# One of the three second-key matrices that VectorE builds for each gate-matrix batch moves to GpSimd

## The chip, the core and the metric

The kernel runs on one core of a Trainium2 chip. The metric is the device time of one execution in microseconds (us). An engine reaches data in SBUF (on-chip memory, 128 partitions) or PSUM (where TensorE writes); GpSimd's queue here otherwise only issues gathers (indirect DMAs that fetch table rows by index).

## What is computed

A hybrid encoder block over 1,024 tokens of width 1,024, in float32: two attention branches, gating, and then an expert layer. The change lies in the expert layer:

```python
def peer_ffn(xn, wq, subkeys, u_tab, v_tab):
    # top-16 of 128 keys on each side, top-16 of the pairs
    e_idx = i1 * 128 + i2                 # one of 128*128 experts, 8 heads x 16 per token
    gates = softmax(top_s)
    u = take(u_tab, e_idx);  a = einsum('cd,chkd->chk', x, u)
    w = gates * gelu(a)
    v = take(v_tab, e_idx);  out = einsum('chk,chkd->cd', w, v)
```

Each token picks 128 experts (8 heads of 16), each named by a first and a second key of 128.

## The kernel before

The 1,024 tokens are 8 tiles of 128, worked off in groups of 1, 2, 2 and 3 tiles (`SIZES`). For each group a front part runs: projections, attention, gating, and the search for the experts. The expert layer itself is done in two ways.

**The first five tiles** (the slotted ones) gather. For every expert slot m of 640, GpSimd fetches 128 rows of `peer_u` into one of five `ubuf` and, 20 slots later in the order (`LAG`), 128 rows of `peer_v` into one of five `vbuf` (`gather`, L1648 to L1660; 512 KB each). A gather waits until VectorE is done with the row block that stood in its buffer five slots ago. VectorE makes a dot product (`dot`, L1579) and adds a weighted row (`add_row`, L1594). These slots are spread over the later front parts and the last stage by the table `SLOTS`: 275 of them stand beside the fronts, none in the gate-matrix stage, the rest beside the block stage.

**The last three tiles** (`DENSE`) read the whole of both tables once. First, the *gate-matrix stage* turns each token's 128 (first key, second key, gate) triples into a 128x128 matrix of gates: with a one-hot matrix of the first keys, `e1`, and one of the second keys scaled by the gates, `e2`, the product of the two on TensorE is the matrix. `NBATCH` is 96 batches of `TB` = 4 tokens. For each batch q

- VectorE makes all four `e1` matrices in one TENSOR_TENSOR (L1559) and three of the four `e2` matrices, one TENSOR_SCALAR each (L1562): compare the row 0..127 (`iota`) with a token's key, then multiply by its gate;
- ScalarE makes the fourth `e2` in two steps, a distance (L1174) and a Relu (L1179), and copies batches out of PSUM to `staged` (L1199);
- TensorE waits for both (`s_e`, `s_e_last`) and multiplies (L932; each float32 product is two matmuls, so eight a batch);
- SyncE stores every fourth batch's buffer to the scratch `g_d` in HBM (L643).

`e1` and `e2` have two buffers, so VectorE waits for the product of batch q-2 before it writes batch q. The products turn in six PSUM banks.

Then comes the *block stage*, 128 blocks of 128 experts: TensorE scores a block against the tokens (L941), ScalarE applies Gelu (L1206), VectorE multiplies by the gates read back from `g_d` in chunks of 16 blocks (L1572), and TensorE adds the rows up (L949). VectorE's 365 remaining slots stand between the blocks. The first chunk of gates (`load_gates(0)`, L634) is loaded once all batches are stored.

Of the kernel before, what the change touches and what calls it, by code (L numbers as in the profile page):

```python
# [20 lines left out]
ALU = mybir.AluOpType  # L21
# [3 lines left out]
P = 128  # L25
# [14 lines left out]
TB = 4  # L40
NBATCH = DT // TB
# [132 lines left out]
def schedule():  # L174

    stages = [front_steps(g) for g in range(1, GROUPS)] + [dense_steps()]
    total = SLOTTED * SL
    lo, hi = 1.0, 8.0
    for _ in range(60):
        lam = (lo + hi) / 2  # L180
        if sum(slots_at(lam, *c) for st in stages for _, *c in st) < total:
            lo = lam
        else:
            hi = lam
    out, done, spent = [], 0, 0.0
    for i, steps in enumerate(stages):
        counts, heads = [], 0
        for k, *c in steps:
            spent += slots_at(hi, *c)
            assert k != "norm" or i == len(stages) - 2 or done >= SL * (min(sum(SIZES[:i + 2]), SLOTTED) - XB) + LAG  # L190
            heads += k == "scores a"
            known = i + 1 if not deferred(i) or heads >= 2 * NH else i
            upto = min(int(spent + 1e-6), SL * sum(SIZES[:known]), total)
            counts.append(upto - done)
            done = upto
        out.append(counts)
    out[-1][-1] += total - done
    return out


SLOTS = schedule()
# [12 lines left out]
def encoder_kernel(nc, x, g_mix, b_gate, q_norm_g, k_norm_g, rel_bias, sink, g_ffn, peer_u, peer_v, g_final,  # L214
# [19 lines left out]
    with ExitStack() as ctx:  # L234
        def sb(name, shape, dt=F32):
            return ctx.enter_context(nc.sbuf_tensor(name, shape, dt))

        def sem(name):
            return ctx.enter_context(nc.semaphore(name))
# [16 lines left out]
        iota = sb("iota", [P, P])  # L256
# [66 lines left out]
        idxT = arena[:, 4096:4096 + 384 * DENSE].rearrange("p (t c n) -> p t c n", t=DENSE, c=3)  # L323
# [3 lines left out]
        e2 = arena[:, 3072:4096].rearrange("p (b t n) -> p b t n", b=2, t=TB)  # L327
# [62 lines left out]
        s_idxT = sem("s_idxT")  # L390
        s_away = sem("s_away")
        s_e_last = sem("s_e_last")
        s_gw = [sem(f"s_gw{i}") for i in range(3)]
        s_gc = [sem(f"s_gc{i}") for i in range(2)]
        s_blk = [sem(f"s_blk{i}") for i in range(NRING)]
# [36 lines left out]
        def bank(key):  # L432
            return ps[:, BANKS[SLOT[key][0]], :]

        def wait_full(eng, key):
            b, u = SLOT[key]
            eng.wait_ge(s_full[b], u + 1)

        def freed(ins, key):
            return ins.then_inc(s_free[SLOT[key][0]], 1)  # L440
# [24 lines left out]
        def wait_free(eng, *ks):  # L465
            for b in range(NBK):
                uses = [SLOT[k][1] for k in ks if SLOT[k][0] == b]
                if uses:
                    eng.wait_ge(s_free[b], max(uses) + 1)
# [4 lines left out]
        def users(t, n, ring):  # L474

            if n >= ring:
                return t, n - ring
            return (t - 1, SL - 1 - (SL - 1 - n) % ring) if t else None

        def nth(t, n):  # L480

            return t * SL + n + 1 + RING
# [211 lines left out]
        def _(pe):  # L694
            def claim(key):
                b, u = SLOT[key]
                if u:
                    pe.wait_ge(s_free[b], u)
                return bank(key)

            def full(ins, key):
                ins.then_inc(s_full[SLOT[key][0]], 1)
# [222 lines left out]
            def gate_matrix(q):  # L925
                if q == 0:
                    wait_free(pe, *[("gt", tt) for tt in range(DENSE)])
                o = claim(("gm", q))
                pe.wait_ge(s_e, q + 1)
                pe.wait_ge(s_e_last, q + 1)  # L930
                for k in range(TB):
                    ins = pe.matmul(o.rearrange("p (i t) -> p t i", t=TB)[:, k, :], e2[:, q % 2, k, :], e1[:, q % 2, k, :], start=True, stop=True)  # L932
                full(ins, ("gm", q))
# [19 lines left out]
            def dense():  # L953
                for q in range(NBATCH):
                    gate_matrix(q)
                    yield
                wait_free(pe, *LAST_GM)
                for b in range(NB + 2):
                    if b < NB:
                        scores_of_block(b)  # L960
                    if b >= 2:
                        rows_of_block(b - 2)
                    yield
# [280 lines left out]
        def _(dve):  # L1244
# [64 lines left out]
            for p in range(NT + 1):  # L1309
# [4 lines left out]
                if 1 <= p <= NT:  # L1314
                    q = p - 1
# [4 lines left out]
            def queries(g):  # L1320
                for i, key in enumerate(queries_of(g)):
                    _, _, c, tt = key
                    norm_rotate(NT + 2 * FIRST[g] + i, key, 4, 0, FIRST[g] + tt, qtok[:, tt, :, c, :], s_qr)
                    yield
                for _ in range(2 * NPAIR):
                    yield
# [221 lines left out]
            def dense():  # L1548
                for tt in range(DENSE):
                    key = ("gt", tt)  # L1550
                    wait_full(dve, key)
                    freed(dve.tensor_copy(idxT[:, tt, :, :], bank(key)[:, 0:3 * P].rearrange("p (c n) -> p c n", c=3)), key)
                wait_free(dve, *[("gt", tt) for tt in range(DENSE)])
                dve.tensor_scalar(minus, idxT[:, :, 2, :], -1.0, None, ALU.mult).then_inc(s_idxT, 1)
                for q in range(NBATCH):
                    tt, t0 = divmod(q * TB, P)
                    if q >= 2:
                        wait_full(dve, ("gm", q - 2))
                    dve.tensor_tensor(e1[:, q % 2, :, :], iota[:].unsqueeze(1).to_broadcast([P, TB, P]),  # L1559
                                      idxT[:, tt, 0, t0:t0 + TB].unsqueeze(2).to_broadcast([P, TB, P]), ALU.is_equal)  # L1560
                    for k in range(TB - 1):
                        ins = dve.tensor_scalar(e2[:, q % 2, k, :], iota[:], idxT[:, tt, 1, t0 + k:t0 + k + 1], idxT[:, tt, 2, t0 + k:t0 + k + 1],  # L1562
                                                ALU.is_equal, ALU.mult)
                    ins.then_inc(s_e, 1)
                    yield
                for b in range(NB + 2):
                    if 1 <= b <= NB:
                        c = (b - 1) // RB
                        dve.wait_ge(s_gl, b)
                        dve.wait_ge(s_gc[c % 2], 16 * (c // 2 + 1))  # L1570
                        p3 = pw[(b - 1) % 3].rearrange("p (u n) -> p u n", u=NSUB)
                        dve.tensor_tensor(p3, p3, gchunk[c % 2][:, :, (b - 1) % RB, :], ALU.mult).then_inc(s_pm, 1)  # L1572
                    yield
# [64 lines left out]
            for g in range(GROUPS):  # L1638
                merge(g, front(g), slots)
            merge(GROUPS, dense(), slots)  # L1640
            for _ in slots:
                pass
# [5 lines left out]
        @block.gpsimd  # L1648
        def _(pool):
            def gather(kind, t, n, indices):  # L1650
                rows, table, ring, landed = (ubuf, u_tab, NU, s_u_row) if kind == "u" else (vbuf, v_tab, NV, s_v_row)
                user = users(t, n, ring)
                if user:
                    ut, un = user
                    if kind == "u":
                        pool.wait_ge(s_dot, ut * SL + un + 1 + RING)
                    else:
                        pool.wait_ge(s_vd, nth(ut, un))
                    pool.nop(nofuse=True)
                pool.indirect_dma_start(rows[n % ring][:], None, table[:, :], bass.IndirectOffsetOnAxis(indices[:, n:n + 1], 0)  # L1660
                                        ).then_inc(landed[n % ring], 16)

            def experts():
                for m in range(SLOTTED * SL + LAG):
                    v = m - LAG
                    t = m // SL
                    if t < SLOTTED:
                        if m % SL == 0:
                            pool.wait_ge(s_cidx, t + 1)
                        gather("u", t, m % SL, idx[:, t, :])  # L1670
                    if v >= 0:
                        t = v // SL
                        gather("v", t, v % SL, idx[:, t, :])
                    yield

            for _ in experts():
                pass


_INS = ['x', 'g_mix', 'b_gate', 'q_norm_g', 'k_norm_g', 'rel_bias', 'sink', 'g_ffn', 'peer_u', 'peer_v', 'g_final']  # L1680
# [37 lines left out]
```

## Time and profile before

| | |
|---|---|
| median of 3 runs | 3369.27 us (3364.75 to 3373.54) |
| the profiled execution | 3369.62 us, its span 3367.8 us |
| TensorE busy | 2849.5 us, 85% of the span |
| VectorE busy | 2408.2 us, 72% |
| GpSimd busy | 1460.9 us, 43%, all but four memsets of it gathers |
| gate-matrix stage | from 1789.7 to 1924.3 us, 4% of the span |
| block stage | from 1925.1 us to near the end |

The shares are means over stages with different limits. What matters for a change in one stage are the rows of that stage: which engine is never idle there, who waits for whom from one batch to the next, and what the next stage starts with.

### The profile page before, as it was taken

The numbers are of one execution on the slowest core, as the hardware profiler recorded it, in microseconds if no ns is written. First come the engines' busy times: TensorE is split into PE (matmuls) and PEld (weight loads), VectorE is DVE, ScalarE is ACT, GpSimd is POOL, SyncE is SP. The second block draws the span as 40 slices with busy tenths as digits, with TensorE's granted clock in tenths as the row PEclk, the third lists the DMA queues.
The fourth block names the chain that finished last, engine by engine and source line by source line (L and its number), as shares of the span: only waits on it lengthen the run. The fifth ranks groups of instructions, "written<-read, shape, count | busy, mean of one in ns | idle before, by whom it ended". The sixth has DMA issues, their size and how long they took to land.

```text
span 3367.8 us, 34683 instructions
## 1 busy us (share of the span) xinstructions
PE 2849.5 (85%) x11282; PEld 1876.9 (56%) x11282; DVE 2408.2 (72%) x5145; ACT 649.5 (19%) x1378; POOL 1460.9 (43%) x1284
## 2 busy tenths in 40 slices
PE   7877888686895969897756889899989999989993
PEld 6777567574674847655435645455545455545551
DVE  3315787599875989787799967676757666765767
ACT  2311441013411135410106800000000000000000
POOL 0000446314464135476100056665656556665654
PEclk9998899797997979898888999999999999999997
DMA  5236779955799558699513599999999999999996
GB/s 179 100 143 214 261 245 408 352 201 209 253 378 396 198 177 287 220 387 400 193 61 125 206 399 409 403 399 388 407 389 371 391 387 385 399 403 378 382 378 236
DMA packets 290191, 1018.68 MB, mean 302 GB/s; under 512 B 28963, under 2 KB 69179, under 8 KB 271836
## 3 DMA queue, kind: packets, MB, share of 16 engines
q0 software_dynamic: 184320, 671.17, 52.6%
q1 hardware_dynamic: 105692, 345.30, 27.1%
q8 instruction: 91, 1.49, 0.2%
q14 instruction: 88, 0.72, 0.1%
HBM read 978.60 MB, written 37.75 MB: 302 GB/s over the span
## 4 chain that ended last, share of the span: by engine, by line
PE 56%; DVE 20%; DMA 13%; issue 6%; ACT 3%; SPq 2%; POOL 1%; DVEq 0%; ACTq 0%; POOLq 0%
PE ps L941 17%; PE ps L949 17%; DVE hcur L1594 3%; PE ps L932 3%; DMA vbuf<-in_peer_v_dram,idx 3%; PE ps L821 3%; PE ps L858 3%; DMA wbuf<-in_wpk_dram 3%; PE ps L789 2%; DMA wbuf<-in_peer_v_dram 2%; DVE ubuf L1579 2%; PE ps L899 1%; PE ps L864 1%; DMA out_dram<-hcur 1%; PE ps L875 1%
## 5 line engine op out<-in xcount | busy, mean ns | idle before, releaser
L1660 POOL DMA_INDIRECT ubuf<-in_peer_u_dram,idx x640 | 771.6, 1206 | 1287.5 <-DVE a L1579 785.8
L1660 POOL DMA_INDIRECT vbuf<-in_peer_v_dram,idx x640 | 689.1, 1077 | 592.4 <-DVE hcur L1594 403.2
L1594 DVE SCALAR_TENSOR_TENSOR hcur<-vbuf,w,hcur 128x1024 f32<-128x1024 f32 x640 | 823.3, 1286 | 86.9 <-DMA vbuf<-in_peer_v_dram,idx 83.4
L1579 DVE CUSTOM_DVE_ANT_0 ubuf<-ubuf,xn 128x1024 f32<-128x1024 f32 x640 | 780.2, 1220 | 66.5 <-DMA ubuf<-in_peer_u_dram,idx 65.2
L941 PE MATMUL ps<-qxT,wbuf 128*128 128x384 f32 x1376 | 462.3, 490 | 29.2 <-DMA wbuf<-in_peer_v_dram 28.3
L941 PEld LDWEIGHTS ps<-qxT,wbuf 128*128 128x128 f32 x1376 | 263.1, 192 | 232.8 <-issue 42.7
L949 PE MATMUL ps<-wbuf,arena 128*128 128x512 f32 x780 | 347.2, 595 | 11.8 <-DVE arena L1572 11.8
L899 PE MATMUL ps<-qxT,wbuf 128*128 128x256 f32 (+2 forms) x1024 | 240.4, 390 | 21.9 <-DMA gwide<-in_skt_dram 21.2
L949 PEld LDWEIGHTS ps<-wbuf,arena 128*128 128x128 f32 x780 | 148.9, 191 | 186.4 <-issue 157.6
L858 PE MATMUL ps<-gwide,wbuf 128*128 128x256 f32 (+2 forms) x1024 | 242.0, 392 | 2.7 <-ACT oT L1078 2.7
L941 PE MATMUL ps<-qxT,kv 128*128 128x384 f32 x672 | 228.4, 494 | 16.2 <-DMA kv<-in_peer_v_dram 16.2
L899 PEld LDWEIGHTS ps<-qxT,wbuf 128*128 128x128 f32 x1024 | 178.4, 198 | 67.3 <-DMA gwide<-in_skt_dram 23.2
L1206 ACT ACTIVATE arena<-ps 128x384 f32<-128x384 f32 x86 | 42.2, 490 | 890.7 <-PE ps L941 890.7
L858 PEld LDWEIGHTS ps<-gwide,wbuf 128*128 128x128 f32 x1024 | 183.3, 199 | 53.4 <-ACT oT L1078 4.3
L941 PEld LDWEIGHTS ps<-qxT,kv 128*128 128x128 f32 x672 | 129.8, 194 | 117.2 <-issue 23.4
L789 PE MATMUL ps<-kv,qxT 128*128 128x512 f32 x256 | 143.3, 691 | 54.0 <-ACT arena L1055 28.6
L821 PE MATMUL ps<-kv,arena 128*128 128x64 f32 x1376 | 177.6, 280 | 2.3 <-ACT arena L1073 2.3
L875 PE MATMUL ps<-wbuf,gwide 128*128 128x256 f32 x512 | 122.6, 404 | 66.4 <-DMA wbuf<-in_wpk_dram 35.7
L821 PEld LDWEIGHTS ps<-kv,arena 128*128 128x128 f32 x1376 | 173.5, 201 | 2.9 <-ACT arena L1073 2.9
L864 PE MATMUL ps<-oT,wbuf 128*128 128x256 f32 (+2 forms) x512 | 127.1, 393 | 29.2 <-DMA wbuf<-in_wpk_dram 29.2
L875 PEld LDWEIGHTS ps<-wbuf,gwide 128*128 128x128 f32 x512 | 104.0, 205 | 84.9 <-DMA wbuf<-in_wpk_dram 37.0
L932 PE MATMUL ps<-arena 128*128 128x128 f32 x768 | 110.2, 288 | 26.5 <-issue 22.5
(210 smaller groups left out, 3203.6 us busy)
## 6 DMA issues: line engine op xcount, KB each, us to landing
wbuf<-in_wpk_dram SPq DMA_DIRECT2D x114, 1024.0 KB, 7.5
wbuf<-in_ut_dram SPq DMA_DIRECT2D x86, 512.0 KB, 6.8
wbuf<-in_peer_v_dram SPq DMA_DIRECT2D x86, 512.0 KB, 9.2
kv<-in_ut_dram SPq DMA_DIRECT2D x42, 512.0 KB, 6.8
kv<-in_peer_v_dram SPq DMA_DIRECT2D x42, 512.0 KB, 9.2
g_scratch<-kv SPq DMA_DIRECT2D x16, 1024.0 KB, 3.9
gwide<-g_scratch SPq DMA_DIRECT2D x4, 3072.0 KB, 34.1
arena<-g_scratch SPq DMA_DIRECT2D x4, 3072.0 KB, 39.5
```

Of the source, the lines that this page charges most:

```text
L789: ins = pe.matmul(ps[:, 6 * (a % 2) + b, :], q, kaT[:, b * 512:(b + 1) * 512], start=True, stop=True)
L821: ins = pe.matmul(ps[:, 4 + tile % 2, (n % NH) * HD:(n % NH + 1) * HD], pt[:, (b - lo) * P:(b - lo + 1) * P], vab[:, b, kind * P + half * ...
L858: ins = pe.matmul(o[:, 0:n * P], w[:, k, cols], nT[:, k, 0:n * P], start=k == 0, stop=k == DK - 1)
L864: ins = pe.matmul(o[:, 0:n * P], w[:, 4 * br + k, cols], oT[:, 4 * br + k, 0:n * P], start=k == 0, stop=k == 3)
L875: ins = pe.matmul(o[:, 0:WC], mixT[:, k, tt * P:(tt + 1) * P], w[:, k, :], start=k == 0, stop=k == DK - 1)
L899: ins = pe.matmul(o[:, 0:n * P], w[:, k, (i % 2) * P:(i % 2 + 1) * P], qxT[:, k, 0:n * P], start=k == 0, stop=k == DK - 1)
L932: ins = pe.matmul(o.rearrange("p (i t) -> p t i", t=TB)[:, k, :], e2[:, q % 2, k, :], e1[:, q % 2, k, :], start=True, stop=True)
L941: ins = pe.matmul(ps[:, 4 + b % 2, 0:DT], w[:, k, :], qxT[:, k, 0:DT], start=k == 0, stop=k == DK - 1)
L949: ins = pe.matmul(ps[:, DBANK[tt] + j, :], pw[b % 3][:, tt * P:(tt + 1) * P], v[:, j * 512:(j + 1) * 512], start=b == 0, stop=b == NB - 1)
L1579: dve.tensor_tensor_reduce(ubuf[n % NU][:], ubuf[n % NU][:], xn[:, b, :], 1.0, 0.0, ALU.mult, ALU.add, a16[:, n // TOPK % 2, k:k + 1]).the ...
L1594: dve.scalar_tensor_tensor(out=h, in0=vbuf[n % NV][:], scalar=w16[:, n // TOPK % 2, n % TOPK:n % TOPK + 1], in1=h, op0=ALU.mult, op1=ALU.a ...
L1660: pool.indirect_dma_start(rows[n % ring][:], None, table[:, :], bass.IndirectOffsetOnAxis(indices[:, n:n + 1], 0)).then_inc(landed[n % rin ...
```

## The change

GpSimd makes the third `e2` matrix of each batch (place TB-2), with the instruction that VectorE used; VectorE makes two, ScalarE the fourth as before. TensorE waits for a third semaphore, `s_e_pool`. On GpSimd's queue the 96 instructions stand in one piece behind the gathers of slot 275 (the 276th), each waiting for the product of batch q-2; every later gather stands behind all of them.

```diff
@@ gate_matrix (TensorE)
                 pe.wait_ge(s_e, q + 1)
                 pe.wait_ge(s_e_last, q + 1)
+                pe.wait_ge(s_e_pool, q + 1)
@@ dense (VectorE)
-                    for k in range(TB - 1):
+                    for k in range(TB - 2):
                         ins = dve.tensor_scalar(e2[:, q % 2, k, :], iota[:], idxT[:, tt, 1, t0 + k:t0 + k + 1], idxT[:, tt, 2, t0 + k:t0 + k + 1],
                                                 ALU.is_equal, ALU.mult)
@@ GpSimd
-            for _ in experts():
-                pass
+            def matrices():
+
+                pool.wait_ge(s_idxT, 1)
+                for q in range(NBATCH):
+                    tt, t = divmod(q * TB + TB - 2, P)
+                    if q >= 2:
+                        wait_full(pool, ("gm", q - 2))
+                    pool.tensor_scalar(e2[:, q % 2, TB - 2, :], iota[:], idxT[:, tt, 1, t:t + 1], idxT[:, tt, 2, t:t + 1],
+                                       ALU.is_equal, ALU.mult).then_inc(s_e_pool, 1)
+
+            beside_fronts = sum(sum(c) for c in SLOTS[:-1])
+            for m, _ in enumerate(experts()):
+                if m == beside_fronts:
+                    matrices()
```

On VectorE's queue, at the start of the gate-matrix stage, before (a wait in brackets is for a semaphore; `s_full` of a bank tells that a product stands in it):

```order
L1554 TENSOR_SCALAR arena<-arena 128x384 [waits s_free5,s_free4,s_free3]
L1559 TENSOR_TENSOR arena<-iota,arena 128x512
L1562 TENSOR_SCALAR arena<-iota,arena 128x128 x3
L1559 TENSOR_TENSOR arena<-iota,arena 128x512
L1562 TENSOR_SCALAR arena<-iota,arena 128x128 x3
L1559 TENSOR_TENSOR arena<-iota,arena 128x512 [waits s_full0]
```

and in the changed kernel, whose lines are numbered two higher there:

```order
L1556 TENSOR_SCALAR arena<-arena 128x384 [waits s_free5,s_free4,s_free3]
L1561 TENSOR_TENSOR arena<-iota,arena 128x512
L1564 TENSOR_SCALAR arena<-iota,arena 128x128 x2
L1561 TENSOR_TENSOR arena<-iota,arena 128x512
L1564 TENSOR_SCALAR arena<-iota,arena 128x128 x2
L1561 TENSOR_TENSOR arena<-iota,arena 128x512 [waits s_full0]
```

One TENSOR_SCALAR of three is gone from each batch; nothing else moved on this queue.

On GpSimd's queue, at the end of the gathers beside the fronts, before:

```order
L1660 DMA ubuf<-in_peer_u_dram,idx 128x1024 [waits s_dot]
L1660 DMA vbuf<-in_peer_v_dram,idx 128x1024 [waits s_vd]
L1660 DMA ubuf<-in_peer_u_dram,idx 128x1024 [waits s_dot]
L1660 DMA vbuf<-in_peer_v_dram,idx 128x1024 [waits s_vd]
L1660 DMA ubuf<-in_peer_u_dram,idx 128x1024 [waits s_dot]
```

and in the changed kernel:

```order
L1662 DMA ubuf<-in_peer_u_dram,idx 128x1024 [waits s_dot]
L1662 DMA vbuf<-in_peer_v_dram,idx 128x1024 [waits s_vd]
L1685 ISA
L1685 TENSOR_SCALAR arena<-iota,arena 128x128 [waits s_idxT]
L1685 TENSOR_SCALAR arena<-iota,arena 128x128
L1685 TENSOR_SCALAR arena<-iota,arena 128x128 [waits s_full0]
...
L1685 TENSOR_SCALAR arena<-iota,arena 128x128 [waits s_full3]
L1662 DMA ubuf<-in_peer_u_dram,idx 128x1024 [waits s_dot]
```

The 96 matrices and one instruction ahead of them, an ISA row (it names a code library for GpSimd), stand between two gathers that followed each other.

## Rows read from the trace of the kernel before

**Rows 1.** The profile page's first line.
```profile
span 3367.8 us, 34683 instructions
```
**Rows 2.** Stages: length, busy PE, PEld, DVE, ACT, POOL, clock, DMA share, GB/s.
```profile
1789.70:1796.70 7.00, 5.26 (x24) 4.96 (x24) 5.78 (x17) 4.26 (x11) 0.00 (x0) 0.54 0.00 0
1796.70:1919.50 122.80, 100.92 (x717) 86.69 (x717) 122.74 (x358) 112.26 (x269) 0.00 (x0) 1.00 0.46 189
1924.00:1965.00 41.00, 28.32 (x80) 15.33 (x79) 20.72 (x30) 7.14 (x10) 17.07 (x17) 0.83 0.98 355
1965.00:3340.00 1375.00, 1304.61 (x3509) 670.28 (x3507) 948.88 (x1242) 71.63 (x158) 837.84 (x727) 0.98 1.00 388
```
**Rows 3.** Groups by line, 1789 to 1926: count, busy us, mean ns, idle before.
```profile
L1562 DVE TENSOR_SCALAR arena<-iota,arena 128x128 f32<-128x128 f32 x288 | 82.0, 341 | 0.0
L1559 DVE TENSOR_TENSOR arena<-iota,arena 128x512 f32<-128x512 f32 x96 | 65.7, 684 | 1.3 <-PE ps L932 1.2
```
**Rows 4.** Timeline of one batch: start, duration, engine, line.
```profile
1810.48 0.69 DVE L1559 TENSOR_TENSOR arena<-iota,arena 128x512 f32<-128x512 f32 x1
...
1811.08 0.86 DVE L1562 TENSOR_SCALAR arena<-iota,arena 128x128 f32<-128x128 f32 x3
...
1811.85 0.69 DVE L1559 TENSOR_TENSOR arena<-iota,arena 128x512 f32<-128x512 f32 x1
...
1812.04 1.13 PE L932 MATMUL ps<-arena 128*128 128x128 f32 x8 [0.24 <-issue]
...
1813.22 0.69 DVE L1559 TENSOR_TENSOR arena<-iota,arena 128x512 f32<-128x512 f32 x1
```
**Rows 5.** Timeline of ScalarE, one batch that waits for nothing.
```profile
1797.16 0.39 ACT L1174 ACTIVATE arena<-iota,arena 128x128 f32<-128x128 f32 x1
1797.45 0.56 ACT L1199 COPY kv<-ps 128x512 f32<-128x512 f32 x1
1797.96 0.49 ACT L1179 ACTIVATE arena<-arena 128x128 f32<-128x128 f32 x1
1798.36 0.39 ACT L1174 ACTIVATE arena<-iota,arena 128x128 f32<-128x128 f32 x1
```
**Rows 6.** Timeline of VectorE and GpSimd side by side, block stage.
```profile
1957.24 0.54 DVE L1572 TENSOR_TENSOR arena<-arena,gwide 128x384 f32<-128x384 f32 x1
...
1957.30 1.30 POOL L1660 DMA_INDIRECT ubuf<-in_peer_u_dram,idx  x1 [0.30 <-issue]
...
1960.08 1.21 DVE L1579 CUSTOM_DVE_ANT_0 ubuf<-ubuf,xn 128x1024 f32<-128x1024 f32 x1
1960.14 1.96 POOL L1660 DMA_INDIRECT ubuf<-in_peer_u_dram,idx  x1 [0.30 <-issue]
...
1961.23 1.27 DVE L1594 SCALAR_TENSOR_TENSOR hcur<-vbuf,w,hcur 128x1024 f32<-128x1024 f32 x1
...
1963.60 1.31 DVE L1594 SCALAR_TENSOR_TENSOR hcur<-vbuf,w,hcur 128x1024 f32<-128x1024 f32 x1
1963.65 0.94 POOL L1660 DMA_INDIRECT ubuf<-in_peer_u_dram,idx  x1 [0.30 <-issue]
```
**Rows 7.** Timelines of VectorE and of GpSimd at the end of the fronts.
```profile
1623.16 0.80 DVE L1421 TENSOR_SCALAR arena<-oT,st 128x1024 f32<-128x1024 f32 x1
...
1623.75 1.01 POOL L1660 DMA_INDIRECT vbuf<-in_peer_v_dram,idx  x1 [0.30 <-issue]
```
**Rows 8.** GpSimd's gathers before 1789 us, by tile: count, min/median/max ns, first and last.
```profile
L1660 POOL DMA_INDIRECT ubuf<-in_peer_u_dram,idx x279: 932/1051/1984, 344.5 to 1625.1; - x140
L1660 POOL DMA_INDIRECT vbuf<-in_peer_v_dram,idx x258: 932/937/2486, 397.7 to 1623.7; - x129
```
**Rows 9.** The chain that ended last, from gates to blocks: start, us, what.
```profile
1924.97 5.76 DMA g_scratch<-gwide
...
1930.85 21.11 DMA gwide<-g_scratch
...
1952.05 0.57 DVE arena L1572
```
**Rows 10.** Timeline of GpSimd around the gate-matrix stage.
```profile
1625.07 0.96 POOL L1660 DMA_INDIRECT ubuf<-in_peer_u_dram,idx  x1 [0.30 <-issue]
1926.14 0.94 POOL L1660 DMA_INDIRECT vbuf<-in_peer_v_dram,idx  x1 [300.12 <-DVE hcur L1594]
```
**Rows 11.** The stretch between the stages; columns as in rows 2.
```profile
1924.00:1926.00 2.00, 1.13 (x6) 0.70 (x5) 1.37 (x3) 1.69 (x2) 0.00 (x0) 1.00 0.16 66
```

More of the change, by code:

```diff
@@ L392, in encoder_kernel @@
         s_e_last = sem("s_e_last")
+        s_e_pool = sem("s_e_pool")
         s_gw = [sem(f"s_gw{i}") for i in range(3)]
```

## The prediction, made before the changed kernel was run

> **What bounds the kernel now.** Of a span of 3367.8 us [rows 1] the change touches a stage of about 135. I read the windows by stage first, to see who is never idle where. In the gate-matrix stage it is VectorE: in the steady part, 1796.7 to 1919.5 us, it is busy 122.74 of 122.80 us, TensorE 100.92, ScalarE 112.26, and GpSimd does nothing [rows 2]. The groups by line say the same: before its 288 TENSOR_SCALARs VectorE is never idle, before its 96 TENSOR_TENSORs for 1.3 us in all [rows 3]. The timeline of one batch gives the steps [rows 4]: from the start of `e1` to the first `e2` 0.60 us (1810.48 to 1811.08), from there to the next `e1` 0.77 us for three, so 0.257 us each; the durations overlap a little (three that last 341 ns take 0.86). A batch is 0.60 + 0.77 = 1.37 us.
>
> The same rows hold a second limit, which sits almost exactly as high: the loop through the two buffers. The third `e2` ends at 1811.08 + 0.86 = 1811.94, TensorE starts 0.10 later, works 1.13 us, and 0.05 us after its end, at 1813.22, VectorE starts the `e1` that needed this product. From the `e1` at 1810.48 to that at 1813.22 are 2.74 us for two batches, 1.37 each. ScalarE, where it waits for nothing, goes from one distance to the next in 1798.36 - 1797.16 = 1.20 us [rows 5].
>
> **What the change takes off VectorE.** One TENSOR_SCALAR a batch: VectorE's own work falls to 0.60 + 2 x 0.257 = 1.11 us, and the loop to (0.60 + 0.257 + 0.34 + 0.10 + 1.13 + 0.05) / 2 = 1.24 us. The loop is then the highest limit, above ScalarE's 1.20. If nothing came in its place, 94 batches (96 without the two that find empty buffers) would save 94 x (1.37 - 1.24) = 12.2 us. A third semaphore for TensorE to look at is counted at nothing; if it cost as much as the whole 0.10 us of today's hand-over, the loop would be 1.29 and the gain 7.5 us.
>
> **What it puts on GpSimd, and what that does to VectorE.** This is the term that decides. No row shows GpSimd computing. Its only longer work is the gather, 0.94 us when undisturbed, and it reads one column of indices from SBUF. Beside VectorE that same gather behaves in a telling way [rows 6]. Started at 1960.14, 0.06 us behind a dot product (two inputs in SBUF) that ends at 1961.29, it lasts 1.96 us: 1.02 more, which is the rest of the dot product, 1.15, less 0.13. Started at 1957.30 behind a TENSOR_TENSOR with two inputs in SBUF that ends at 1957.78, it lasts 1.30: 0.36 more, the rest of 0.48 less 0.12. At 1623.75 it lands in a one-input TENSOR_SCALAR of 1,024 elements that ends 0.21 later and lasts 1.01: 0.07 more [rows 7]. That TENSOR_SCALAR takes 0.80 us for 1,024 elements where a TENSOR_TENSOR takes 0.69 for 512 [rows 4, 7], so it runs near two elements a cycle of the other's one. So GpSimd's access to SBUF waits for the end of the running VectorE instruction of exactly these two kinds, and these two kinds are all that VectorE does in the gate-matrix stage. And it goes the other way too: the weighted add lasts 1.27 us alone and 1.31 where a gather starts 0.05 us behind it and comes out undisturbed at 0.94 [rows 6]: VectorE was held for 0.04 us, while one column was read. The new instruction reads two columns and 128 elements a partition, and writes 128.
>
> So I treat the two engines as taking turns. VectorE then needs 1.11 us a batch plus h, the time for which GpSimd's instruction keeps it out. The nearest rows bound h: above 0.34 us if GpSimd were as fast as VectorE at the same instruction [rows 3], below 0.94 us if it held for as long as a whole gather [rows 6]; and 0.04 us is the far lower end, if only a moment of it excludes VectorE. The work is a stream of 128 elements through a slower engine, with several reads that each must find their turn, so I take the middle of the first two, h = 0.64. The batch is then 1.11 + 0.64 = 1.75 us. The loop is lower, (1.20 + 0.64 + 0.10 + 1.13 + 0.05) / 2 = 1.56 us, even with GpSimd's share behind VectorE's. The stage grows by 94 x (1.75 - 1.37) = +35.7 us. With h = 0.34 it is 94 x 0.08 = +7.5, with 0.94 it is 94 x 0.68 = +63.9.
>
> The Trainium skill states this as a rule in "SBUF — State Buffer", section "Who interferes with whom": VectorE and GpSimd share a pair of ports, an exclusive lock; a VectorE instruction in a two-port mode, or with two SBUF inputs against a GpSimd instruction that reads SBUF, and the GpSimd instruction fully block each other, and whichever came first keeps the pair for its whole length. The traces agree for GpSimd as the one that waits (1.96 us against 0.94); for VectorE as the one that waits no row has an instruction of this length. By the rule, the sum is the one above with a large h; without it, it is the saving of 12 us.
>
> **The queue behind it.** Gathers of slots 276 and later now stand behind the matrices. Before, 279 u gathers and 258 v gathers were issued by 1625.1 us [rows 8]; now it is 276 and 256 when slot 275 is through. Five gathers of 0.52 MB, 2.6 MB, move from a time when nothing hung on them to the end of the gate-matrix stage. There the chain is the last store, 5.76 us, and the first chunk of gates, 21.11 us, up to the first L1572 [rows 9], while the DMA engines are full (0.98, 355 GB/s) [rows 2]. 2.6 MB at 355 to 388 GB/s are 6.7 to 7.4 us; about 2 us of that fit into 1924 to 1926, where the DMAs run at 66 GB/s because the gathers start only at 1926.14 [rows 10, 11]. So +5 us, between 0 (if the chunk isn't held up, or the blocks win it back) and +7. The block stage has little room to win it back: DMA share 1.00, TensorE busy 1304.6 of 1375 us [rows 2].
>
> The ISA row ahead of the first matrix costs nothing that shows: GpSimd is idle for 300.12 us there [rows 10], and it runs when the queue reaches it, some 160 us before the stage. "GPSIMD Engine Reference" in the Trainium skill, section "Instruction dispatch", puts the first call after such a load at about 6 us; if it were paid inside the stage, after the wait, the sum would be 6 us higher.
>
> **The sum.** 3369.6 (the span and 1.8 around it, 0.3 above the median of the runs) + 35.7 + 5 = 3410.3, about 3410 us, 1.2% slower.
>
> **The rivals.**
>
> *The engines don't get in each other's way* (faster). Then the loop of 1.24 us holds, as long as GpSimd's instruction takes no more than 2 x 1.24 - 1.28 = 1.20 us, and 0.94 would do. For it: VectorE was held only 0.04 us by a gather. Against it: the waits of 0.07 to 1.02 us [rows 6, 7]. 3369.6 - 12.2 + 0 to 5 = 3357 to 3362. Chance 0.12, half of it beyond 0.3%.
>
> *A short hold* (near no change). GpSimd streams 128 elements nearly as fast as VectorE, h = 0.26 to 0.40. With h = 0.26 the batch is again 1.37, which is the point where the sign turns: GpSimd must not hold VectorE for longer than the 0.26 us that it takes off it. To h = 0.40, 1.51 us, +13 us. With the gathers 3370 to 3388. Chance 0.22, 0.13 of it within 0.3%. The same skill page, section "Elementwise — side-by-side cycle accounting", gives GpSimd about 2.6 cycles an element for two inputs at 1.2 GHz, an estimate of 0.28 us for 128 elements without its fixed costs; by that the time is about 3376.
>
> *The clock falls too* (slower still). TensorE would be busy 1.13 of 1.75 us, less than now. In the first 7 us of the stage it was granted 0.54 of full speed, about the lower level, 1.2 GHz, and 24 matmuls took 5.26 us, 1.75 for eight [rows 2]. If the clock stayed there, the loop would be (1.20 + 0.64 + 0.10 + 1.75 + 0.05) / 2 = 1.87 us, another 11 us: 3421, and up to 3440 with h = 0.94. Chance 0.12.
>
> *The forecast*, h from 0.4 to 0.94 at full clock, 3388 to 3440: chance 0.54.
>
> **Chances and range.** A measurement of this kernel tells about 0.3%, 10 us, from no change. Faster by more than that: half of the first rival, 0.06. Within: its other half and 0.13 of the short hold, 0.19. Slower: 0.75. The range runs from 3370 (the first rival left out) to 3440.
>
> **What would show it.** In the profile after: the windows of the gate-matrix stage some 36 us longer; e1 or `e2` on VectorE longer than 684 and 341 ns, or with gaps that GpSimd ends; GpSimd's instruction with a duration well over what it needs alone. If the loop alone bounds, the batch reads 1.24 us and VectorE waits for TensorE before each `e1`. If VectorE's durations are unchanged and the batch is long, GpSimd itself is the bound (it waits for ports but takes none), and my mechanism is half wrong. The first L1572 should come about 32 us behind the last batch instead of 28. What would make me wrong altogether is that GpSimd's reads are brief and buffered, like its column of indices.

## The result, and the profile after

| | us |
|---|---|
| kernel before, median of 22 runs | 3373.12 (3364.75 to 3382.16) |
| changed kernel, median of 22 runs | 3379.39 (3373.13 to 3387.30) |
| ratio, with 95% interval | 1.0020 [1.0012, 1.0028] |
| profiled execution, before and after | 3369.62 and 3376.42 |

The change makes the kernel about 6 us slower, 0.2%. That is less than the 0.3% (10 us) called "no change" in the prediction, though 22 runs of each tell it from zero. The forecast was 3410. So the sign and the range held, and the size did not: of +40.7 us, 6.3 came. The prediction had given a time within 0.3% of before a chance of 0.19.

I cut both profiled executions at the same three events: the first `e1`, the first score matmul of a block (L941 before, L943 after), and the first gate multiply (L1572 before, L1574 after).

| stretch, us | before | after | difference |
|---|---|---|---|
| start to first `e1` | 1789.7 | 1788.5 | -1.2 |
| gate-matrix stage | 135.4 | 136.2 | +0.8 |
| hand-over: block 0's scores to the first gates | 26.9 | 33.2 | +6.3 |
| first gate multiply to the end of the span | 1415.8 | 1416.7 | +0.9 |
| sum | 3367.8 | 3374.6 | +6.8 |

The stage that was to grow by 35.7 us grew by 0.8. Here are its windows after (columns as in [rows 2]: length, busy PE, PEld, DVE, ACT, POOL, clock, DMA share, GB/s):

```profile
1788.50:1795.80 7.30, 5.72 (x27) 5.56 (x28) 4.73 (x14) 4.29 (x12) 5.14 (x4) 0.52 0.00 0
1795.80:1919.50 123.70, 100.57 (x718) 86.51 (x717) 104.69 (x270) 108.33 (x270) 112.39 (x90) 1.00 0.46 188
1924.00:1965.00 41.00, 22.22 (x58) 11.84 (x59) 14.19 (x21) 7.03 (x10) 16.57 (x18) 0.79 1.00 366
```

VectorE was busy for all of the steady part before; now it is busy 104.69 of 123.70 us and waits for the rest. TensorE does as before, ScalarE is busy 108.33 us (before 112.26 of 122.80), and the engine that comes closest to full is GpSimd, with 112.39, which is 91%. The clock is 1.00, as it was. The groups by line, 1789 to 1935 us, say who waits for whom and how long one instruction takes:

```profile
L1685 POOL TENSOR_SCALAR arena<-iota,arena 128x128 f32<-128x128 f32 x96 | 120.3, 1259 | 188.6 <-DVE arena L1556 175.1 <-PE ps L934 13.6
L934 PE MATMUL ps<-arena 128*128 128x128 f32 x768 | 110.1, 289 | 27.4 <-POOL arena L1685 23.6 <-ACT arena L1181 3.8
...
L1561 DVE TENSOR_TENSOR arena<-iota,arena 128x512 f32<-128x512 f32 x96 | 66.3, 691 | 22.0 <-PE ps L934 22.0
L1564 DVE TENSOR_SCALAR arena<-iota,arena 128x128 f32<-128x128 f32 x192 | 57.3, 341 | 0.0
```

VectorE's instructions last 691 and 341 ns, against 684 and 341 before [rows 3]: nothing holds them. GpSimd's one lasts 1259 ns on average, and TensorE now idles for 23.6 us behind it. Two batches on the timeline:

```profile
1812.34 0.69 DVE L1561 TENSOR_TENSOR arena<-iota,arena 128x512 f32<-128x512 f32 x1 [0.44 <-PE ps L934]
...
1812.41 2.50 POOL L1685 TENSOR_SCALAR arena<-iota,arena 128x128 f32<-128x128 f32 x2 [0.26 <-PE ps L934]
...
1813.46 0.69 DVE L1561 TENSOR_TENSOR arena<-iota,arena 128x512 f32<-128x512 f32 x1
...
1813.94 1.46 PE L934 MATMUL ps<-arena 128*128 128x128 f32 x9 [0.52 <-POOL arena L1685]
...
1815.11 0.69 DVE L1561 TENSOR_TENSOR arena<-iota,arena 128x512 f32<-128x512 f32 x1 [0.44 <-PE ps L934]
...
1815.17 1.38 POOL L1685 TENSOR_SCALAR arena<-iota,arena 128x128 f32<-128x128 f32 x1 [0.26 <-PE ps L934]
```

From GpSimd's start at 1812.41 to its start for the next pair at 1815.17 are 2.76 us for two batches, 1.38 each; it was 1.37 before. The chain of waits shows the same loop at the end of the stage, and the hand-over behind it:

```profile
1920.06 1.39 POOL arena L1685
1921.45 0.14 issue
1921.59 2.27 PE ps L934 x16
...
1924.56 6.56 DMA g_scratch<-gwide
...
1931.23 26.55 DMA gwide<-g_scratch
...
1957.88 0.57 DVE arena L1574
```

So the new limit is 1.39 (GpSimd's instruction) + 0.14 + 1.13 (eight matmuls) + 0.10 = 2.76 us for the two buffers. It sits by chance where VectorE's 1.37 sat. In the hand-over the store takes 6.56 us instead of 5.76 and the chunk of gates 26.55 instead of 21.11 [rows 9]. GpSimd's queue shows what stands beside them; after the last matrix it issues gathers back to back:

```profile
1920.06 2.51 POOL L1685 TENSOR_SCALAR arena<-iota,arena 128x128 f32<-128x128 f32 x2 [0.25 <-PE ps L934]
1922.73 1.63 POOL L1662 DMA_INDIRECT ubuf<-in_peer_u_dram,idx  x1 [0.16 <-issue]
...
1934.60 0.94 POOL L1662 DMA_INDIRECT vbuf<-in_peer_v_dram,idx  x1 [0.31 <-issue]
```

These are ten gathers from 1922.73 to 1934.60. Before, five ran from 1926.14 to 1931.11, and the sixth came at 1937.32. Five more gathers in the same time is what the order on the queue promised.

### The profile page after: what moved, and what is told of

The parts are those of the page before. It is cut to its first block, busy times and chain, and to the rows that moved or that the text cites. A ratio compares the mean times of both kernels' runs of the same rounds, so it can differ in the third digit from the quotient of the medians.

```text
span 3374.6 us, 34780 instructions
## 1 busy us (share of the span) xinstructions
PE 2857.8 (85%) x11282; PEld 1884.0 (56%) x11282; DVE 2385.9 (71%) x5049; ACT 644.8 (19%) x1378; POOL 1573.8 (47%) x1380
## 4 chain that ended last, share of the span: by engine, by line
PE 56%; DVE 20%; DMA 12%; issue 5%; POOL 3%; ACT 3%; SPq 1%; DVEq 0%; ACTq 0%; POOLq 0%
PE ps L943 18%; PE ps L951 18%; DVE hcur L1596 4%; DMA vbuf<-in_peer_v_dram,idx 3%; PE ps L822 3%; PE ps L859 3%; DMA wbuf<-in_wpk_dram 3%; PE ps L790 2%; DVE ubuf L1581 2%; POOL arena L1685 2%; PE ps L934 2%; PE ps L876 2%; PE ps L900 2%; PE ps L865 1%; DMA out_dram<-hcur 1%
## 5 line engine op out<-in xcount | busy, mean ns | idle before, releaser
L1662 POOL DMA_INDIRECT vbuf<-in_peer_v_dram,idx x640 | 680.1, 1063 | 291.6 <-issue 188.8
L943 PE MATMUL ps<-qxT,wbuf 128*128 128x384 f32 x1376 | 461.3, 489 | 28.2 <-DMA wbuf<-in_peer_v_dram 27.3
L943 PEld LDWEIGHTS ps<-qxT,wbuf 128*128 128x128 f32 x1376 | 262.9, 191 | 230.6 <-issue 42.7
L943 PE MATMUL ps<-qxT,kv 128*128 128x384 f32 x672 | 229.0, 495 | 19.3 <-DMA kv<-in_peer_v_dram 19.3
L1685 POOL TENSOR_SCALAR arena<-iota,arena 128x128 f32<-128x128 f32 x96 | 120.3, 1259 | 188.6 <-DVE arena L1556 175.1
L943 PEld LDWEIGHTS ps<-qxT,kv 128*128 128x128 f32 x672 | 130.0, 194 | 120.6 <-issue 23.9
```

The source lines that it names most:

```text
L943: ins = pe.matmul(ps[:, 4 + b % 2, 0:DT], w[:, k, :], qxT[:, k, 0:DT], start=k == 0, stop=k == DK - 1)
L1685: pool.tensor_scalar(e2[:, q % 2, TB - 2, :], iota[:], idxT[:, tt, 1, t:t + 1], idxT[:, tt, 2, t:t + 1], ALU.is_equal, ALU.mult).then_inc( ...
```

## The experiments

In what follows `e1` and `e2` in code type are the matrices, and e1 to e9 in plain type are the experiments.

After the result I had two theories for the short stage. **Theory H** (the prediction's, with a smaller hold): VectorE is still held, by about 0.26 us a batch, so that its 1.11 is 1.37 again. **Theory N**: VectorE isn't held at all, and GpSimd's own instruction closes a slower loop through the two buffers. For the +6 us the gathers were to be told from the matrices.

### e1: the order of the gathers alone

The kernel before, with GpSimd parked at the same place in its queue until the gate matrices are nearly through, and nothing computed there.

```diff
-            for _ in experts():
-                pass
+            beside_fronts = sum(sum(c) for c in SLOTS[:-1])
+            for m, _ in enumerate(experts()):
+                if m == beside_fronts:
+                    wait_full(pool, ("gm", NBATCH - 3))
+                    pool.nop(nofuse=True)
```

> The kernel before with one thing of the change: GpSimd holds back the gathers behind slot 275 until the product of the last batch but two stands in PSUM, and makes no matrix; VectorE still makes three. Theory Q (the whole loss is the five gathers that now fall into the first load of gates): stage as before, 1.37 us a batch, from the end of the matrices to the first L1572 33 to 34 us instead of 27.5, so 5 to 6.5 us slower than before, as slow as the changed kernel. Rival (the matrices on GpSimd cost something that the stage's length does not show): within 2 us of before.

Measured: 3378.91 (12 runs), ratio to before 1.0013 [1.0003, 1.0023]. The stage is that of before (135.3 us), the hand-over 31.8 us, 4.9 more than before. Its chain:

```profile
1930.91 7.76 DMA g_scratch<-gwide
...
1938.79 24.04 DMA gwide<-g_scratch
```

So the moved gathers slow the kernel without any matrix on GpSimd.

### e2: the changed kernel, with the gathers filled up first

`matrices()` is called three slots later, between the u row and the v row of a slot, where both rings of rows are full. GpSimd can't issue anything more there anyway.

```diff
                         gather("u", t, m % SL, idx[:, t, :])
+                    if m == beside_fronts + 3:
+                        matrices()
                     if v >= 0:
...
-            for m, _ in enumerate(experts()):
-                if m == beside_fronts:
-                    matrices()
+            for _ in experts():
+                pass
```

> The changed kernel with GpSimd's 96 matrices behind the gathers of u row 278 and v row 257, the last ones that were issued beside the fronts before. Theory Q: the hand-over is 27.5 us again, the batch stays at 1.38, so within 2 us of before. Rival: it stays 6 us slower.

Measured: 3373.17 (12 runs), ratio 0.9997 [0.9985, 1.0008]. The stage stays at 136.2 us, the hand-over falls to 26.4:

```profile
1922.92 3.86 DMA g_scratch<-gwide
...
1926.90 22.51 DMA gwide<-g_scratch
```

e1 adds the delay without the matrices, e2 keeps the matrices without the delay. e1 shows 4.9 of the 6.3 us and e2 takes all of them back, so nearly all of the +6 us belongs to the gathers' order, and not to the work moved to GpSimd.

### e3: e2 with four buffers

If a loop through two buffers bounds the stage, four take that bound away, and the next one shows. `e1` and `e2` go into columns 0 to 4095 of the arena, and every wait on product q - 2 becomes one on q - 4.

```diff
-        e1 = arena[:, 2048:3072].rearrange("p (b t n) -> p b t n", b=2, t=TB)
-        e2 = arena[:, 3072:4096].rearrange("p (b t n) -> p b t n", b=2, t=TB)
+        NE = 4
+        e1 = arena[:, 0:512 * NE].rearrange("p (b t n) -> p b t n", b=NE, t=TB)
+        e2 = arena[:, 512 * NE:1024 * NE].rearrange("p (b t n) -> p b t n", b=NE, t=TB)
...
-                    if q >= 2:
-                        wait_full(pool, ("gm", q - 2))
+                    if q >= NE:
+                        wait_full(pool, ("gm", q - NE))
```

> As the kernel with the gathers first, and e1 and e2 with four buffers instead of two, so VectorE and GpSimd wait for the product of batch q-4. Theory L (the batch of 1.38 us is the loop GpSimd 1.39, TensorE 1.13, twice 0.12, over two batches): the loop is gone, the batch falls to the largest of VectorE 1.11, ScalarE 1.20 and GpSimd's own pace, 1.12 to 1.39, so about 1.25, and the kernel is about 11 us faster than before. Theory H (the engines exclude each other, h is real and only hidden by the loop): VectorE 1.11 plus h of at least 0.27, the batch stays at 1.38 or grows.

Measured: 3354.84 (3343.93 to 3367.51, 6 runs), ratio 0.9949 [0.9930, 0.9967], so 17 us faster than before. The stage takes 114.9 us. The window 1800 to 1890 us (columns as above) and VectorE's next steps on the timeline:

```profile
1800.00:1890.00 90.00, 87.29 (x624) 75.21 (x623) 89.71 (x235) 90.00 (x234) 90.00 (x79) 1.00 0.55 224
```

```profile
1810.94 0.69 DVE L1562 TENSOR_TENSOR arena<-iota,arena 128x512 f32<-128x512 f32 x1
...
1811.55 0.60 DVE L1565 TENSOR_SCALAR arena<-iota,arena 128x128 f32<-128x128 f32 x2
...
1812.10 0.69 DVE L1562 TENSOR_TENSOR arena<-iota,arena 128x512 f32<-128x512 f32 x1
```

The batch is 1.155 us (from 1810.94 to the `e1` at 1814.41 are three), shorter than the 1.25 that I had expected. VectorE, idle for 0.3 us in all from 1797 to 1900, does its 1.11 us in it: GpSimd's instruction takes about 0.04 us a batch from it at most. That is a bound, and not a measured hold, because ScalarE keeps the same pace of 1.16 where VectorE does less or nothing (e4, e6). Theory H wanted 1.37 here. It falls.

### e4 to e6: what GpSimd waits for

The changed kernel again, in which VectorE leaves out part of its matrices from the third batch on. In e4 it writes one element (left out: `e1` and its two `e2`), in e5 it makes `e1` only (left out: its `e2`), in e6 its two `e2` only (left out: `e1`).

```diff
# e4
+                    if q < 2:
...
+                    else:
+                        ins = dve.memset(e1[:, q % 2, 0, 0:1], 0.0)
# e5
...
+                    else:
+                        ins = dve.tensor_tensor(e1[:, q % 2, :, :], iota[:].unsqueeze(1).to_broadcast([P, TB, P]),
+                                          idxT[:, tt, 0, t0:t0 + TB].unsqueeze(2).to_broadcast([P, TB, P]), ALU.is_equal)
# e6
...
+                    if q < 2:
+                        dve.tensor_tensor(e1[:, q % 2, :, :], iota[:].unsqueeze(1).to_broadcast([P, TB, P]),
+                                          idxT[:, tt, 0, t0:t0 + TB].unsqueeze(2).to_broadcast([P, TB, P]), ALU.is_equal)
```

> The changed kernel in which VectorE makes e1 and e2 only for the first two batches and then one element a batch, so its part of the gate matrices is left out. Theory A (GpSimd's instruction waits for VectorE's): it lasts 0.95 us or a little more, always the same, and the loop gives (0.95 + 0.13 + 1.13 + 0.10) / 2 = 1.16, ScalarE 1.20 the batch. Theory B (the duration is its own software's): 1.12 to 1.39 us as before, the batch 1.38.

> The changed kernel in which VectorE makes from the third batch on only e1, its one instruction with two inputs in SBUF (0.60 us from start to start), and leaves out its e2. Theory A (GpSimd's instruction, 0.79 us alone in the run without VectorE's part, waits for the end of a running VectorE instruction of either kind): started 0.07 us behind an e1 it lasts 0.79 plus about 0.5, so 1.25 to 1.4; the others 0.79 to 1.1. Theory A2 (only the two-port e2 instructions make it wait): 0.79 throughout.

> The changed kernel in which VectorE makes e1 only for the first two batches and then only its two e2 matrices (0.26 us each). Theory A: GpSimd's instruction lasts 0.79 plus at most 0.26 for each time that it must wait, so 0.9 to 1.1. Theory A2 (only two-port instructions): 1.1 to 1.4 as in the changed kernel. Theory A3 (only two inputs in SBUF): 0.79.

One run of each: 3356.65, 3378.91 and 3354.98 us. The timelines, e4 first:

```profile
1811.66 0.79 POOL L1688 TENSOR_SCALAR arena<-iota,arena 128x128 f32<-128x128 f32 x1 [0.37 <-PE ps L934]
```

e5:

```profile
1809.49 5.20 POOL L1689 TENSOR_SCALAR arena<-iota,arena 128x128 f32<-128x128 f32 x4
...
1812.10 0.69 DVE L1568 TENSOR_TENSOR arena<-iota,arena 128x512 f32<-128x512 f32 x1 [0.74 <-PE ps L934]
```

e6:

```profile
1811.46 0.66 DVE L1565 TENSOR_SCALAR arena<-iota,arena 128x128 f32<-128x128 f32 x2 [0.60 <-PE ps L934]
1811.52 0.86 POOL L1686 TENSOR_SCALAR arena<-iota,arena 128x128 f32<-128x128 f32 x1 [0.39 <-PE ps L934]
```

Alone, GpSimd's instruction takes 0.79 us. Beside the two `e2` it takes 0.86, and they take 0.66 instead of 0.60. (I had expected 0.95 in e4, and 0.9 to 1.1 in e6.) Beside `e1`, which reads two operands in SBUF, it takes 5.20 / 4 = 1.30. The wait for `e1` is what makes GpSimd slow: e5, with nearly half of VectorE's work gone, still has the batch at 1.33 us, and GpSimd, busy for 85.39 of the 90 us from 1800 to 1890, is itself the limit there, while e4 and e6 run at 1.16. In these two ScalarE is busy for all of those 90 us and TensorE for 87.2; sixteen matmuls in a row take 2.24 to 2.27 us in the changed kernel, at most 1.14 for eight, so ScalarE rather than TensorE sets the 1.16. The windows of e4 and then e5 (columns as in [rows 2]):

```profile
1800.00:1890.00 90.00, 87.25 (x625) 75.34 (x624) 4.60 (x78) 90.00 (x235) 61.79 (x79) 1.00 0.54 223
1800.00:1890.00 90.00, 76.43 (x540) 65.61 (x541) 46.94 (x68) 84.24 (x203) 85.39 (x68) 1.00 0.46 188
```

### e7: GpSimd writes zeros in place of its matrix

A memset of the same 128 x 128 floats reads nothing. The kernel leaves GpSimd's `e2` matrix out (zeros stand there).

```diff
-                    pool.tensor_scalar(e2[:, q % 2, TB - 2, :], iota[:], idxT[:, tt, 1, t:t + 1], idxT[:, tt, 2, t:t + 1],
-                                       ALU.is_equal, ALU.mult).then_inc(s_e_pool, 1)
+                    pool.memset(e2[:, q % 2, TB - 2, :], 0.0).then_inc(s_e_pool, 1)
```

> The changed kernel in which GpSimd fills its matrix with zeros (a memset, which reads nothing) instead of computing it, so the output is another. It tests the loop of the prediction with a fast GpSimd: VectorE 1.20, hand-over 0.10, TensorE 1.13 and 0.05 over two batches, 1.24 us a batch, if the memset lasts under 1.1 us; the stage some 12 us shorter than before. If the batch stays at 1.37, something other than GpSimd's duration holds it.

One run: 3365.87 us. The memset lasts 0.20 us, and the pair of batches is that of the loop through VectorE:

```profile
1811.54 0.69 DVE L1561 TENSOR_TENSOR arena<-iota,arena 128x512 f32<-128x512 f32 x1
...
1812.89 0.69 DVE L1561 TENSOR_TENSOR arena<-iota,arena 128x512 f32<-128x512 f32 x1
...
1814.01 0.69 DVE L1561 TENSOR_TENSOR arena<-iota,arena 128x512 f32<-128x512 f32 x1
```

1814.01 - 1811.54 = 2.47 for two, 1.235 each. That is the 1.24 us which the prediction worked out for this loop from [rows 4]. The stage takes 122.9 us, 12.5 less than before, where 12.2 was the saving predicted for this case. With GpSimd quick, VectorE's saved TENSOR_SCALAR is worth what it was said to be worth.

### e8: a long stream on GpSimd

The changed kernel, with one more TENSOR_SCALAR on GpSimd ahead of the real one in each batch, 512 columns wide, into columns 0 to 1023 of the arena, where nobody reads it.

```diff
+                    pool.tensor_scalar(arena[:, (q % 2) * 512:(q % 2 + 1) * 512], gfin[:, 0:512], idxT[:, tt, 1, t:t + 1], idxT[:, tt, 2, t:t + 1],
+                                       ALU.is_equal, ALU.mult)
```

> The changed kernel in which GpSimd does, ahead of each of its matrices, one more TENSOR_SCALAR of the same kind over 512 elements a partition that nobody uses. GpSimd then reads SBUF nearly all the time. Theory H (VectorE is kept out for as long as GpSimd's instruction reads): e1 (691 ns) and e2 (341 ns) on VectorE come out 0.3 us or more longer, or leave gaps between them. Theory N (VectorE loses some 0.04 us to each GpSimd instruction, however long it is): they last 0.69 to 0.75 and 0.34 to 0.38, and the batch is GpSimd's own pace alone, 0.79 + 0.2 to 0.6 for the small one and 1.5 to 3 us for the wide one.

One run: 3556.16 us. On the timeline VectorE's `e1` starts inside GpSimd's short instruction, and its two `e2` start and end inside GpSimd's stream:

```profile
1809.72 0.79 POOL L1687 TENSOR_SCALAR arena<-iota,arena 128x128 f32<-128x128 f32 x1
1809.91 0.79 DVE L1561 TENSOR_TENSOR arena<-iota,arena 128x512 f32<-128x512 f32 x1 [2.15 <-PE ps L934]
...
1810.49 2.24 POOL L1685 TENSOR_SCALAR arena<-gfin,arena 128x512 f32<-128x512 f32 x1
...
1810.62 0.88 DVE L1564 TENSOR_SCALAR arena<-iota,arena 128x128 f32<-128x128 f32 x2
```

Locked out until 1812.73, VectorE would have shown over 2 us here; it shows 0.88 where 0.60 is normal. Locked out until 1810.51, `e1` would have lasted 0.60 us longer; it lasts 0.79 where 0.69 is normal, and GpSimd's instruction beside it keeps the 0.79 us that it takes alone. The groups by line, 1789 to 1900 us:

```profile
L1564 DVE TENSOR_SCALAR arena<-iota,arena 128x128 f32<-128x128 f32 x66 | 27.0, 448 | 0.0
L1561 DVE TENSOR_TENSOR arena<-iota,arena 128x512 f32<-128x512 f32 x33 | 24.5, 743 | 53.6 <-PE ps L934 53.6
```

GpSimd's instructions cost one of VectorE's 50 to 110 ns on average (743 against 691, 448 against 341). For `e1` that is what Theory N said; for `e2` it is more than Theory N's 0.34 to 0.38 us and far less than Theory H's 0.3 us on top. GpSimd slows VectorE somewhat, and doesn't shut it out.

### e9: four buffers in the kernel before

The edit of e3's buffers (`NE` is 4) on the kernel before, without any matrix on GpSimd. Its waits:

```diff
-                    if q >= 2:
-                        wait_full(dve, ("gm", q - 2))
+                    if q >= NE:
+                        wait_full(dve, ("gm", q - NE))
```

> The kernel before with four buffers of e1 and e2 instead of two, GpSimd as before, VectorE making three matrices. It tells what the buffers bring without the change. Theory V (the batch before is VectorE's own work, 1.37 us, as well as the loop): the loop goes and VectorE stays, so the batch is 1.37 and the time within 2 us of before. Rival (the loop alone was the bound): 1.2 to 1.3 us, 7 to 15 us faster.

Measured: 3372.67 (12 runs), ratio 0.9993 [0.9980, 1.0006]. The batch stays at 1.37 us and VectorE is never idle:

```profile
1800.00:1890.00 90.00, 75.30 (x532) 64.98 (x532) 90.00 (x263) 82.51 (x200) 0.00 (x0) 0.99 0.46 188
```

The prediction had found two limits at the same height, VectorE's own work and the loop; lifting only the loop brings nothing here. In the changed kernel the work was lifted and a loop through GpSimd of 1.38 us took its place. e3 lifts both. VectorE's mean durations in e9 are 712 and 369 ns, with nothing on GpSimd and the step still 1.37, so a longer mean duration alone is no cost; e3 is read by its steps, and in e8 the step from `e1` to the first `e2` (1809.91 to 1810.62, 0.71 us against 0.60) says the same as the durations.

## Why the prediction was wrong in its size

**What bounds the kernel before: right.** VectorE's work and the loop, both 1.37 us. e9 shows the first of them alone to hold the stage, e7 and e3 show the second to bound once the first is gone.

**What the change takes off VectorE: right.** 1.11 us (e3 has 1.155 with everything that GpSimd adds) and a loop of 1.24 (e7, 1.235). A third semaphore for TensorE to look at costs nothing there: from the end of the last `e2` to TensorE's start are 0.10 us in e7, as before. ScalarE's floor, read as 1.20, is 1.16 (e4, e6).

**What GpSimd's instruction does to VectorE: wrong, and this is the step that failed.** The term h, the time for which VectorE is kept out, was taken as 0.64 us, with 0.34 and 0.94 as bounds; it is at most about 0.04 (e3), the value that the prediction had put down as "the far lower end". +35.7 us was the forecast of the stage, +0.8 came. The row with the answer was there: the weighted add that was held for 0.04 us while a gather ran its full 0.94 [rows 6]. The prediction set it aside, because the new instruction reads more than one column. But a stream of 128 elements holds VectorE no longer (`e1`'s 691 ns against 684), and beside one of 512 an instruction of VectorE loses 0.05 to 0.11 us (e8).

**The turn-taking is one-sided, and a term of it was missing from the sum.** GpSimd does wait for VectorE, as [rows 6] and [rows 7] said: 0.79 us alone (e4), 1.30 beside `e1` alone (e5), 1.26 on average in the changed kernel. In its pair of batches the first instruction starts at 1812.41, 0.07 behind an `e1` that ends at 1813.03, and ends 0.77 behind that. The second starts at 1813.80, beside the `e1` that ends at 1814.15, and ends at 1814.91, 0.76 behind it. The prediction used these rows for the loop too, but added GpSimd's hold to VectorE's time (1.56) and left out of its sum the loop that has no VectorE in it: GpSimd's wait plus work, hand-over, eight matmuls, hand-over. Only the first rival has it, as a condition (at most 1.20 us for GpSimd's instruction), and takes it as met by 0.94 without any wait. That loop is 1.38 and is the limit. It was named under "what would show it" (durations unchanged and the batch long: GpSimd itself is the bound), without a time; from rows of before it could have had one, with GpSimd's instruction between 0.34 and 0.94 long and a wait of some 0.6 for `e1` in front: an estimate of 1.1 to 1.4 us a batch.

**The rule of the shared ports.** The section of the Trainium skill that the prediction cites, "Who interferes with whom" in "SBUF — State Buffer", has the pair of ports locked, for VectorE's two-port modes and for its instructions with two inputs in SBUF against a GpSimd instruction that reads SBUF, by whichever engine came first, for the whole instruction. The runs here agree for GpSimd behind the two-input TENSOR_TENSOR (1.30 against 0.79 us). They don't agree for VectorE behind GpSimd (`e1`, with two inputs, started 0.19 us behind GpSimd's instruction and lost 0.10 us where 0.60 was left of it; two `e2` took 0.88 us inside a stream of 2.24), and hardly for GpSimd behind the one-input TENSOR_SCALAR (0.86 against 0.79). Whether these TENSOR_SCALARs run in a two-port mode no row tells. The measurement decides, and the rival without interference was nearly right about VectorE.

**The queue behind it: right.** +5 us, between 0 and +7, was the forecast; the hand-over grew by 6.3 us, in e1 by 4.9, and in e2 it was 0.5 shorter than before. It is the only large term left of the sum. The first gate multiply was to come about 32 us behind the last batch; it came 34.0 behind it (1957.88 - 1923.86), where before it was about 28.

**The ISA row: right.** It ran some 175 us before the stage and cost nothing that shows: the first matrix starts with the stage, at 1788.7, and none of the 96 lasts over 1.385 us. The trace has both in the rows of L1685:

```profile
L1685 POOL TENSOR_SCALAR arena<-iota,arena x96: 1121/1318/1385, 1788.7 to 1921.4; 128x128 f32<-128x128 f32 x96
L1685 POOLq MODIFY_POOL_CONFIG  x2: 36/36/36, 1613.6 to 1613.7; - x2
```

**The rivals.** "The engines don't get in each other's way" had VectorE right, and its own condition shows why its 12 us didn't come: GpSimd's instruction was to take no more than 1.20 us, and the first of each pair takes 1.39. The measured 3376 to 3379 us fall into the interval of the "short hold", but not by its mechanism: a hold of 0.26 us is ruled out by e3. That the time lies in the stated range is luck: with the true hold the prediction's own limits, VectorE's work and the loop through it, give the first rival's 3357 to 3362 us, below the range, and the loop left out happened to sit where the old limit was. The clock did not fall at 1.38 us a batch. In e8, at about 3.1 us a batch, the window 1800 to 1890 us shows 0.50 of full speed, the lower of the two levels, and eight matmuls take 2.05 us:

```profile
1800.00:1890.00 90.00, 57.30 (x224) 49.87 (x224) 41.92 (x86) 35.10 (x84) 90.00 (x58) 0.50 0.17 71
```

**What the change could have brought.** Its aim holds with the two edits of e3; the four buffers without the reordered gathers were not run in the changed kernel. With GpSimd's instruction in the loop of two buffers, the 0.26 us taken off VectorE come back as GpSimd's wait for `e1`; with four buffers that wait is hidden, and VectorE, ScalarE and GpSimd are all busy throughout at 1.155 us a batch, which is ScalarE's own pace in e4 and e6. The stage is then 20.5 us shorter than before, and nothing is lost in the hand-over (26.9).

## What to carry to other kernels

Moving an instruction to an idle engine helps only if the loop through the buffers has room for that engine's own time, its waits included: work that loop out for each engine in it, and if it comes out at the height of the old limit, give it more buffers in the same change (0.9949 [0.9930, 0.9967] in e3, where the moved matrix without the buffers, e2, and the buffers without the moved matrix, e9, brought nothing). If a queue is parked for long behind new work, park it where its rings are already filled; five gathers left over were worth nearly the whole +6 us. And when rows show an engine waiting, don't take it that the other one waits too: the one row for that direction said 0.04 us, and e3 leaves room for no more.

## What the runs showed that I had not expected

- VectorE hardly waits for GpSimd. The 128x128 TENSOR_SCALAR on GpSimd costs it at most about 0.04 us a batch, a 128x512 one 0.05 to 0.11 us an instruction, while GpSimd's instruction is 0.33 to 0.60 us longer beside a two-input TENSOR_TENSOR on VectorE (1.12 to 1.39 against 0.79). Beside VectorE's two `e2` each side loses little: 0.07 us for GpSimd, 0.06 for VectorE (e6).
- On GpSimd the 128x128 TENSOR_SCALAR takes 0.79 us (0.34 on VectorE), the 128x512 one 2.07 to 2.24, and a memset of 128x128 floats 0.20.
- When GpSimd is free to go on is not fully settled. In the changed kernel its instruction ends 0.77 us behind the end of `e1`, about as if it began only there. In e8 one that starts 0.01 us ahead of an `e1` (1812.73 and 1812.74) lasts 1.29 and ends 0.58 behind it, while the one that starts 0.19 us ahead of an `e1` (1809.72 and 1809.91) lasts 0.79, as if it were alone. So, as far as these two rows show, a head start frees GpSimd somewhere between 0.01 and 0.19 us; what it has done by then, no run shows.
